# Order of the hand-over into and out of the pair loop of a feed-forward stage: who computes the remainders, and when

### What does this kernel compute?

```python
def conv_ffn(h, up_w, conv_w, conv_b, down_w, on_grid):
    u, g = jnp.split(h @ up_w, 2, axis=-1)
    if on_grid:
        B, T, F = g.shape
        rows = T // GRID_W
        g = dwconv3(g.reshape(B, rows, GRID_W, F), conv_w, conv_b, axis=2).reshape(B, T, F)
    return (jax.nn.silu(g) * u) @ down_w

def second_block(...):
    ...
        hx = modulate(rmsnorm_2(x, pre_ffn_g[i]), sh2, sc2)
        yx = conv_ffn(hx, ffn_up_w[i], ffn_conv_w[i], ffn_conv_b[i], ffn_down_w[i], True)
        x = x + g2[..., None, :] * rmsnorm_2(yx, post_ffn_g[i])
```

### What was edited?

Five things are reordered or moved; no arithmetic is added or removed.

1. The token remainders of sets 2 and 3 move from VectorE to GpSimd; VectorE keeps sets 4 and 6 and interleaves them with the two direct blocks' convolution and activation.
2. On GpSimd the additions of t4 and the remainders of set 2 now stand ahead of the weight remainders of direct units 6 and 7; the remainders of set 3 and the first pair's four weight sums stand together ahead of the remainder of product 3.
3. On ScalarE the roundings of sets 4, 6 and 2 stand ahead of the first gate copy and of the rounding of units 6 and 7.
4. All stores of activations are issued by SyncE in place of ScalarE.
5. At the exit of the loop all eight remainders of the first down group are taken by VectorE, spread between its sums, where GpSimd took four of them; the last two roundings on ScalarE come after the last SiLU.

```diff
--- before.py
+++ after.py
@@ -713,8 +713,8 @@
                 for v in range(2):
                     raw_free(s, v)
                     sp.dma_start(raw[(G6.U + v) % 2][:], cols_of(up_w, 0, KD, FFN * (1 - v) + P * s)).then_inc(ev(f"q_in{v}"), 16)
-                if s < 2:
-                    act_store(s)
+                if s < 2 or s >= KD + 1:
+                    act_store(s if s < 2 else s + 1)
             for s in range(2):
                 raw_free(PAIRS, s)
                 unit(G7[0].U + s, (G7[0].U + s) % 2, cols_of(down_w, 0, KD, s * P))
@@ -724,6 +724,7 @@
                     sp.wait_ge(*at("xl_G7", n - 3))
                 sp.dma_start(act_in_t[n % 4], act_d[n * P:(n + 1) * P, :]).then_inc(ev(f"act_in{n % 4}"), 16)
 
+            act_store(KF - 1)
             sp.wait_ge(*at("act_out", 16 * (KF - KD)))
             sp.wait_ge(*at("ffn_silu", KF))
             sp.wait_ge(*at("q_lo", LAST_Q))
@@ -925,9 +926,10 @@
             def tok(k, h):
                 return part(B1[:, k, :], h)
 
-            def down_low(k):
-                pool.wait_ge(*at("xh_G7", k + 1))
-                tt(XL[:, k, :], act_tile(k), XH[:, k, :].bitcast(F32), ALU.subtract).then_inc(ev("xl_G7"), 1)
+            def tok_low(i, k, n):
+                pool.wait_ge(*at("xt_hi", n + 1))
+                H_t, L_t = tokens_of(i)
+                tt(L_t[:, k, :], tok(k + (HK if i == 2 else 0), 0), H_t[:, k, :].bitcast(F32), ALU.subtract).then_inc(ev("xt_lo_p"), 1)
 
             def q_low(q):
                 pool.wait_ge(*at("q_hi", q + 1))
@@ -950,24 +952,26 @@
             for k in range(HK):
                 pool.wait_ge(*at("h2_t1", k + 1))
                 tt(tok(k, 0), tok(k, 1), tok(k, 0), ALU.subtract).then_inc(ev("t1_add"), 1)
-            first_low(6)
-            first_low(7)
             for k in range(HK):
                 pool.wait_ge(*at("t23_add", 2 * k + 2))
                 tt(tok(k + HK, 0), tok(k + HK, 0), tok(k + HK, 1), ALU.subtract).then_inc(ev("t4_add"), 1)
-            for q in range(LAST_Q):
+            for k in range(HK):
+                tok_low(2, k, 2 * HK + k)
+            first_low(6)
+            first_low(7)
+            for q in range(3):
+                q_low(q)
+            for k in range(HK):
+                tok_low(3, k, 3 * HK + k)
+            for n in range(4):
+                weight_sum(0, n)
+            for q in range(3, LAST_Q):
                 q_low(q)
                 s, i = divmod(q, 7)
-                if 1 <= q <= 4:
-                    weight_sum(0, q - 1)
                 if i in (5, 6) and s < PAIRS - 1:
                     for n in range(2 * i - 10, 2 * i - 8):
                         weight_sum(s + 1, n)
-            down_low(0)
-            down_low(1)
             low(G7[0].U, G7[0].U % 2)
-            down_low(2)
-            down_low(3)
             for g in range(len(down)):
                 last = g == len(down) - 1
                 if not last:
@@ -1516,10 +1520,6 @@
                     act.wait_ge(*at("sum_ok", SUMS * s))
                 f(US[:], bank_of(7 * s), ACT.Copy).then_inc(ev("pair_copy"), 1)
 
-            def act_store(s):
-                act.wait_ge(*at("act_sb", s + 3))
-                act.dma_start(act_d[P * s:P * (s + 1), :], T[2]).then_inc(ev("act_out"), 16)
-
             def gate_silu(s):
                 act.wait_ge(*at("cv_ok", 2 * s + 2))
                 act.wait_ge(*at("act_sb", s + 2))
@@ -1540,33 +1540,28 @@
 
             act.wait_ge(*at("x3_out", 32))
             act.wait_ge(*at("bd_ok", 1))
-            high_at(G6.U + 6, 0)
-            first_gate(0)
-            high_at(G6.U + 7, 0)
-            for i in (4, 6):
+            for i in (4, 6, 2):
                 for k in range(HK):
                     tok_high(i, k)
-            q_high(0)
-            q_high(1)
+            first_gate(0)
+            high_at(G6.U + 6, 0)
             first_silu(0)
-            for k in range(HK):
-                tok_high(2, k)
+            high_at(G6.U + 7, 0)
             first_gate(1)
-            q_high(2)
+            for q in range(3):
+                q_high(q)
+            act.wait_ge(unit_used, G6.U + 10)
             for k in range(HK):
                 tok_high(3, k)
+            first_silu(1)
             q_high(3)
             for s in range(PAIRS):
                 last = s == PAIRS - 1
                 q_high(7 * s + 4)
                 pair_copy(s)
                 q_high(7 * s + 5)
-                if s == 0:
-                    first_silu(1)
                 gate_centre(s, 0)
                 q_high(7 * s + 6)
-                if s > KD:
-                    act_store(s - 1)
                 if not last:
                     for i in range(3):
                         q_high(7 * (s + 1) + i)
@@ -1579,9 +1574,8 @@
                     high_at(G7[0].U, 0)
                     down_high(0, 2, HK)
                     gate_centre(s, 1)
-                    down_high(0, HK, KD)
+                    down_high(0, HK, HK + 2)
                     gate_silu(s)
-                    act_store(s)
 
             def fin_copy(n):
                 act.wait_ge(*at("out_ps", n + 1))
@@ -1590,8 +1584,7 @@
                 f(OUT_T[n % 2], PS[2 + n % 2 if n < 4 else n % 2][:], ACT.Copy).then_inc(ev("fin_sb"), 1)
 
             for g, (k0, kc) in enumerate(down):
-                if g:
-                    down_high(g, 0, kc)
+                down_high(g, HK + 2 if g == 0 else 0, kc)
                 if g == 0:
                     act.wait_ge(*at("q_used", LAST_Q))
                 second(G7[g], kc)
@@ -2036,16 +2029,18 @@
                 bank = bank_of(q)
                 pe.wait_ge(*at("q_lo", q + 1))
                 earlier = [p for p in range(q) if bank_of(p) == bank]
-                if q in (0, 2):
-                    pe.wait_ge(taken[q // 2], (G6.T + 3 - q // 2) // 2 + 1)
+                if q == 0:
+                    for b in range(2):
+                        pe.wait_ge(taken[(G6.T + b) % 2], (G6.T + 2 + b) // 2 + 1)
                 elif q == 4:
                     pe.wait_ge(*at("g_sb", 4))
-                elif q == 6:
                     pe.wait_ge(*at("act_sb", 2))
                 elif earlier:
                     pe.wait_ge(*at(*bank_read(earlier[-1])))
-                if s == 0 and i in (2, 3, 4, 6):
-                    pe.wait_ge(*at("xt_lo", HK * (i - 1 if i < 6 else 4)))
+                if s == 0 and i in (2, 3):
+                    pe.wait_ge(*at("xt_lo_p", HK * (i - 1)))
+                elif s == 0 and i in (4, 6):
+                    pe.wait_ge(*at("xt_lo_d", HK * (i - 2) // 2))
                 for k in range(HK):
                     for n, (W, Y) in enumerate(((W_H, X_H), (W_L, X_H), (W_H, X_L))):
                         ins = mm(bank, W[:, k, :], Y[:, k, :], start=(k == 0 and n == 0), stop=(k == HK - 1 and n == 2))
@@ -2681,16 +2676,13 @@
                 return part(B1[:, k, :], h)
 
             def tok_low(i, k):
-                dve.wait_ge(*at("xt_hi", k + 1 + HK * {4: 0, 6: 1, 2: 2, 3: 3}[i]))
+                dve.wait_ge(*at("xt_hi", k + 1 + (0 if i == 4 else HK)))
                 H_t, L_t = tokens_of(i)
-                high = H_t[:, k, :].bitcast(F32)
-                if i in (2, 3):
-                    ins = V.tensor_tensor(L_t[:, k, :], tok(k + HK if i == 2 else k, 0), high, ALU.subtract)
-                elif i == 4:
-                    ins = stt(out=L_t[:, k, :], in0=tok(k + HK, 1), scalar=ADA[:, 3 * KD + HK + k, 0:1], in1=high, op0=ALU.add, op1=ALU.subtract)
+                if i == 4:
+                    src, bias = tok(k + HK, 1), ADA[:, 3 * KD + HK + k, 0:1]
                 else:
-                    ins = stt(out=L_t[:, k, :], in0=tok(k, 1), scalar=BD[:, k:k + 1], in1=high, op0=ALU.add, op1=ALU.subtract)
-                ins.then_inc(ev("xt_lo"), 1)
+                    src, bias = tok(k, 1), BD[:, k:k + 1]
+                stt(out=L_t[:, k, :], in0=src, scalar=bias, in1=H_t[:, k, :].bitcast(F32), op0=ALU.add, op1=ALU.subtract).then_inc(ev("xt_lo_d"), 1)
 
             def conv_sides(c, n):
                 w = n // GRID
@@ -2750,27 +2742,33 @@
                 V.tensor_tensor(tok(k, 1), tok(k + HK, 1), tok(k, 1), ALU.subtract).then_inc(ev("t23_add"), 1)
                 V.tensor_tensor(tok(k + HK, 1), tok(k + HK, 1), tok(k, 0), ALU.subtract).then_inc(ev("t23_add"), 1)
             first_conv(0)
+            for k in range(HK):
+                tok_low(4, k)
             first_act(0)
-            for i in (2, 3, 4):
-                for k in range(HK):
-                    tok_low(i, k)
-            first_conv(1)
             for k in range(HK):
                 tok_low(6, k)
+            first_conv(1)
             first_act(1)
             for s in range(PAIRS):
                 last = s == PAIRS - 1
                 bank_sum(s, 0)
                 gate_conv(s, 0)
-                for n in (1, 2, 3):
+                if last:
+                    down_low(0, 0, 1)
```

(10 more changed lines are left out.)

### What does the profiler show before the change?

The page is one execution under the profiler, slowest core; times in us unless marked ns, Lnnn a source line. Parts: engine busy times, 40 slices in busy tenths (PEclk is TensorE's granted clock), DMA queues, the critical chain, the costliest instruction groups (busy, mean ns, idle before and its releaser), DMA issues. The chain is left out here.

```text
span 2229.4 us, 25149 instructions
## 1 busy us (share of the span) xinstructions
PE 2087.8 (94%) x9640; PEld 1734.2 (78%) x9640; DVE 1252.5 (56%) x1332; ACT 840.8 (38%) x1051; POOL 961.8 (43%) x538
## 2 busy tenths in 40 slices
PE   5999999998999998999998999968899999999996
PEld 4788778787878787788787988846788888878875
DVE  7799988787441666412224675567755555513135
ACT  4343364647341333211334444435343434402132
POOL 1475654555212222221111114637777777722262
PEclk7999999999999998999989999989999999999997
DMA  9631122222113323346746544314212222253132
GB/s 369 201 125 38 41 62 59 62 60 69 45 60 104 104 85 107 115 109 201 252 131 237 200 149 137 91 39 141 67 57 57 79 83 86 66 179 123 43 97 97
DMA packets 269420, 246.65 MB, mean 111 GB/s; under 512 B 7602, under 2 KB 237747, under 8 KB 267267
## 3 DMA queue, kind: packets, MB, share of 16 engines
q1 hardware_dynamic: 266227, 233.70, 33.0%
q10 hardware_dynamic: 3088, 11.54, 1.3%
HBM read 201.36 MB, written 43.84 MB: 110 GB/s over the span
## 5 line engine op out<-in xcount | busy, mean ns | idle before, releaser
L764 POOL TENSOR_TENSOR wl<-raw,wh 128x1024 fp32r<-128x1024 f32 (+2 forms) x157 | 369.2, 2353 | 864.1 <-ACT wh L1001 643.5
L1632 PE MATMUL PS<-XH,wh 128*128 128x512 f32 x1584 | 498.0, 396 | 33.7 <-POOL wl L764 27.7
L1632 PE MATMUL PS<-XH,wl 128*128 128x512 f32 x1584 | 493.1, 393 | 0.0
L1632 PE MATMUL PS<-XL,wh 128*128 128x512 f32 x1584 | 492.0, 392 | 0.0
L1632 PEld LDWEIGHTS PS<-XH,wh 128*128 128x128 f32 x1584 | 298.6, 190 | 104.2 <-POOL wl L764 22.5
L1632 PEld LDWEIGHTS PS<-XH,wl 128*128 128x128 f32 x1584 | 301.1, 190 | 63.8
L1632 PEld LDWEIGHTS PS<-XL,wh 128*128 128x128 f32 x1584 | 300.5, 190 | 63.5
L2246 DVE SCALAR_TENSOR_TENSOR PS<-B,PJ,PS 128x1022 f32<-128x1022 f32 (+7 forms) x197 | 251.1, 1274 | 7.5
L1001 ACT ACTIVATE wh<-raw 128x1024 fp32r<-128x1024 f32 (+1 forms) x100 | 102.4, 1025 | 324.6 <-PE PS L1632 190.5
L1075 ACT ACTIVATE wh<-raw 128x1024 fp32r<-128x1024 f32 (+1 forms) x56 | 54.2, 967 | 268.2 <-PE PS L1632 244.3
L934 POOL TENSOR_TENSOR wl<-SCR,wh 128x512 fp32r<-128x512 f32 x80 | 112.8, 1411 | 75.9 <-ACT wh L1476 75.9
(11 more groups left out here) (404 smaller groups left out, 3703.5 us busy)
## 6 DMA issues: line engine op xcount, KB each, us to landing
B<-in_ada_w SPq DMA_DIRECT2D x48, 512.0 KB, 5.7
raw<-in_ffn_up_w SPq DMA_DIRECT2D x48, 512.0 KB, 4.2
raw<-in_w_in SPq DMA_DIRECT2D x40, 512.0 KB, 3.9
raw<-in_m_in_w SPq DMA_DIRECT2D x29, 512.0 KB, 5.3
mod_tiles<-in_mod_w SPq DMA_DIRECT2D x16, 512.0 KB, 12.8
raw<-in_w_out SPq DMA_DIRECT2D x16, 512.0 KB, 4.4
qkvo_d<-B SPq DMA_DIRECT2D x16, 512.0 KB, 3.5
raw<-in_m_out_w SPq DMA_DIRECT2D x16, 512.0 KB, 4.1
```

The source lines that it names most:

```text
L764: tt(wl[slot][:, 0:kc, :], raw[slot][:, 0:kc, :], wh[slot][:, 0:kc, :].bitcast(F32), ALU.subtract).then_inc(lo_done, 1)
L1632: last = mm(ps[:, c:c + step_n], W[:, k, :], Y[:, k, c:c + step_n], start=(seen == 0), stop=(seen == total - 1))
```

### What were the times without the change?

| | before |
|---|---|
| device time, median of 3 | 2228.81 us |
| profiled execution: its own time / span | 2231.16 / 2229.4 us |
| TensorE busy | 2087.8 us (94%) |
| VectorE busy | 1252.5 us (56%) |
| GpSimd busy | 961.8 us (43%) |
| ScalarE busy | 840.8 us (38%) |
| mean granted TensorE clock | 0.963 |
| direct units 6 and 7 begin | 1537.88 us |
| pair loop, TensorE | 1550 to 1945 us |

### What was expected?

The prediction took TensorE to bound the kernel, with idle time around the change only at the pair loop's entry and exit. Entry +12 and exit -3.8 summed to +8 us: 2237 us, range 2228 to 2247.

### Faster or slower?

Change in run time: +0.82%.

| | before | changed |
|---|---|---|
| device time, median of 6 | 2226.21 us | 2243.36 us |
| lowest to highest | 2217.99 to 2231.16 | 2238.89 to 2246.21 |
| ratio, 95% interval | | 1.0082 (1.0058 to 1.0105) |
| profiled execution, span | 2229.4 | 2236.2 |
| TensorE busy | 2087.8 | 2080.1 |

The change made the kernel 0.8% slower; the ratio is taken over the single runs and not from the two medians, which differ by 17 us. The two spans differ by only 6.8 us because single executions also scatter in code that the change does not touch: direct unit 5 ended at 1534.8 us in this profile of before and at 1522.7 in the changed one, and in the profiles of the experiments anywhere from 1521.8 to 1531.0. So lengths of stretches are compared here, not positions.

What follows compares the result with a forecast made beforehand.

Steps and rivals of the forecast that it cites:

- a time within half a per cent: Whole kernel: device time within half a per cent of before, chance 0.57; faster had 0.05, slower 0.38.
- The entry: Entry of the pair loop: unit 6 13 us later, new waits 8, old later waits of 9.2 mostly gone; +12 us.
- unit 6's weight remainder: Entry, GpSimd: behind four token additions and four token remainders it ends about 1551, so unit 6 starts some 13 us later.
- product 3: Entry, behind unit 7: GpSimd's 17, perhaps 14 us of work against about 9 of TensorE's; new wait 5 to 8, say 7.
- extra wait of 1 us ahead of product 6: Entry, at product 6: perhaps 1 us of waiting for the next weights.
- The loop: Between entry and exit: no engine keeps TensorE waiting, so a new order inside the loop is worth nothing.
- The exit: Exit of the pair loop: remainders on VectorE and the store on SyncE free ScalarE and GpSimd; -3.8 us.

### Why the direction was right and the size wrong

The forecast was 8 us slower (2237, range 2228 to 2247); it came to 17 us by the medians, a ratio of 1.0082 (1.0058 to 1.0105). The time lay in the range, but nearly half of the loss came from a place where the forecast saw none, and of the outcomes it named, the likeliest, a time within half a per cent (0.57), did not come; slower had 0.38. That the time still fell in the range is in part luck: no term of the sum stood for the loop. The main cause of the 17 us is the position of two things in in-order lists: the weights of direct units 6 and 7 behind the token work (the new entry cost 10.6 us, and putting these weights ahead again gave back 7.1) and the activation stores ahead of weight loads on SyncE (8.8 us by themselves). With both put right the kernel took 1.0007 of the time before.

**The entry: the mechanism right in the main, its terms less so.** The forecast said that unit 6's weight remainder, already the last thing TensorE waited for, would stand behind token additions, roundings and remainders and start some 13 us later, that product 3 would wait about 7 us, and the whole entry cost 12. Unit 6's wait grew by 15.8 (3.11 to 18.89 us), product 3's wait was 5.92, and with the new entry alone in the kernel before the stretch from unit 5 to the down projection grew by 10.6 us. The possible extra wait of 1 us ahead of product 6 did not come. Unit 6 waited some 3 us longer than forecast because only the last of the four token remainders (1.8 us) was counted behind the last rounding. GpSimd took 5.90 us for the four and ended 4.4 us behind that rounding (1538.26 against 1533.84), and its weight remainder then took 3.3 us and not 2.48. The figure for product 3 is partly luck. GpSimd's ten operations ahead of it took about 13 us, most of them 1.3 each, where 14 to 17 were forecast; and they began late, which was not forecast. ScalarE's roundings of set 3 wait for the end of unit 7 (the wait ends at 1555.03), and before these ten GpSimd had stood idle for 8.07 us; how much of the 5.92 each of the two made, no run separates. The idle time was spent waiting for ScalarE's rounding of the first products' weights, which the change put behind a gate copy that waits for unit 6's result (GpSimd's row, then ScalarE's, changed kernel):

```profile
1552.39 5.19 POOL L936 TENSOR_TENSOR wl<-raw,wh 128x512 fp32r<-128x512 f32 x3 [8.07 <-ACT wh L1480]
```
```profile
1549.53 1.03 ACT L1500 ACTIVATE SCR<-PS 128x1024 f32<-128x1024 f32 x1 [8.16 <-PE PS L1938]
```

With the weights of units 6 and 7 moved ahead of the token work again, and all else as changed, that stretch shrank by 7.1 us; so their position is the larger part of the entry's cost. Giving the eight token remainders back to VectorE while the weights stayed behind left 16.84 of the 18.89 us, since ScalarE's rounding of those weights was just as late (GpSimd stood idle for it for 7.24 us); the stretch shrank by 5.8 us all the same, most of it behind unit 7. So the amount of GpSimd's work counts too as long as the weights stand behind.

**The loop: the step that failed.** The forecast said that since nothing keeps TensorE waiting in the loop before, a new order inside it is worth nothing. That bounds what can be gained, not what can be lost. The change put each activation store on SyncE ahead of the next pair's two weight loads. SyncE went through its list in order: it waited for the activation and issued the loads 6.5 us later than before, and they took 5.9 us to land in place of 4.3 (medians); GpSimd then waited 3 to 5 us for them in each of the last ten pairs (39.7 us in all), the slack of some 4 us ran out, and TensorE did 803 matmuls in 190 us where it had done 840. That is 8.4 us. It was in sight before the run: in the kernel before the loads go out 4.6 us ahead of the activation and are read 9.3 us after the first is issued, the second having landed some 3.8 us earlier, so a store that waits for the activation, put in front of them, moves them past their slack. It is shown both ways. The kernel before with only the stores moved lost 8.8 us from unit 5 to the down projection; the changed kernel with each store placed behind the loads, on the same engine, had all 840 matmuls back and the stretch was 8.4 us shorter. The Trainium skill says on the page "DMA: Bandwidth & Descriptors", under "Anatomy of one DMA — SWDGE (gpsimd) path", that DMA engines do not wait on semaphores and that any such wait happens on the issuing sequencer before dispatch; these traces agree for SyncE: the loads, themselves free to go, were issued 0.44 us behind the store (1759.51 and 1759.95). The same page, under "Issuing engines are not separate DMA queues", says that transfers run on the same 16 DMA engines whoever starts them; by that the stores are the same traffic on SyncE as on ScalarE, and the run with each store placed behind the loads, TensorE busy 190.00 us of 190.00, agrees. That loads and a store next to each other share those engines fits the loads' 5.9 us too; no run here separates that part of the loss.

**The exit: mis-sized.** The forecast took both waits of the exit, 3.8 us, as gained, and gave no price to four more remainders on VectorE. From the first down matmul to the third tile's copy it took 39.99 us against 39.03: +1.0. The waits did not go, they changed hands: 0.48, 1.45 and 2.54 us for VectorE's remainders in place of 1.1 and 2.7. With eight remainders at 1.2 us beside its sums VectorE became the last, and it still collided with GpSimd (VectorE's rows, then GpSimd's, changed kernel):

```profile
1948.39 4.36 DVE L2738 TENSOR_TENSOR XL<-B,XH 128x1024 fp32r<-128x1024 f32 x2
...
1961.08 3.41 DVE L2732 TENSOR_TENSOR SCR<-SCR 128x1024 f32<-128x1024 f32 x1
```
```profile
1948.13 2.41 POOL L765 TENSOR_TENSOR wl<-raw,wh 128x1024 fp32r<-128x1024 f32 x1 [4.53 <-ACT wh L1005]
...
1959.97 3.44 POOL L765 TENSOR_TENSOR wl<-raw,wh 128x1024 fp32r<-128x1024 f32 x1 [9.43 <-ACT wh L1005]
```

The activation took 3.41 us where it takes 1.22 to 1.43 in the loop; GpSimd's 3.44 us subtraction ran beside it and ended 1.1 us ahead of it. The two remainders took 4.36 where two later took 2.35; GpSimd's subtraction ended 2.2 us ahead of them. The page "SBUF — State Buffer" of the Trainium skill, under "SBUF: two separate sides", says that a VectorE operation with two SBUF inputs and a GpSimd operation that reads SBUF take one port pair as an exclusive lock, and that the one that comes second blocks fully. The rows here agree: what VectorE had left when GpSimd ended, 1.1 and 2.2 us, is about the length of one such operation and of two. Freeing ScalarE of its last store was worth 0.8 us by itself: with the stores alone moved in the kernel before, the exit took 38.23 us.

**The sum.** Entry +10.6, loop +8.8, each measured alone, make 19.4; the changed kernel's stretch grew by 18.6, and its exit by 1.0. With both positions put right and everything else left as changed, the kernel took 1.0007 (0.9996 to 1.0017) of the time before. The two positions are therefore the main cause of the outcome. In the trace of that kernel 3.4 us are left between unit 5 and the down projection and the exit is 0.6 us shorter, 2.8 in all; how the 3.4 divide between the eight remainders on GpSimd and the rest of the new entry no run separates.

### What carries over to other kernels?

In a stage without a single wait on the bottleneck engine a new order had nothing to gain, but it could still lose: for each operation that is inserted into an engine's list, DMA issuers included, ask what it waits for, what stands behind it, and how much slack that has (here some 4 us, against a delay of 6.5 and a transfer 1.6 longer). Put a store that waits for a late result behind the loads that are already free to go. When an operation is already the last that the bottleneck engine waits for, nothing may be put ahead of it on any engine of its chain (here ScalarE's late rounding alone still held TensorE up for 16.84 us, where it had waited 3.11 before the change and 18.89 after).

### What did the hardware show that was not expected?

The same three waits at the exit did not always cost the same clock. In the changed kernel and in the one with the weights put first the granted clock fell after the third wait of 2.5 us, and in three other experiments with the same exit (waits of 0.5, 1.5 and 2.6 us) it stayed at full speed, 2.4 GHz; the exit took 39.99 and 39.98 us in the first two and 38.37, 38.37 and 38.40 in the others. So 1.6 us of the changed kernel's exit is the clock's and not the order's; the exit of the kernel before, 39.03 us, has a fall of the clock in it too (0.83 from 1960 to 1970 us), for about 3.5 us of TensorE's work in each of the two, so the 1.0 us between them is not the clock's. Windows of 10 us that show it, changed kernel and then stores one place later (the last three numbers of a row are granted clock, DMA share and GB/s):

```profile
1960.00:1970.00 10.00, 7.38 (x24) 5.62 (x25) 6.76 (x5) 0.00 (x0) 3.41 (x1) 0.83 0.29 97
```
```profile
1950.00:1960.00 10.00, 6.13 (x26) 4.75 (x27) 7.98 (x6) 1.11 (x2) 3.44 (x1) 1.00 0.17 61
```

Why the clock fell in one and not in the other is left open.
